# Norm row and single-chunk norms at the start, down-product loads by use, second SwiGLU by 512 columns

### Which function is being tuned?

```python
def reference(x, norm_ffn1, w_ffn1_in, w_ffn1_out, norm_mix, w_mix_in, ..., w_mix_out,
              norm_ffn2, w_ffn2_in, w_ffn2_out, norm_final):
    x = x + 0.5 * _swiglu(_rmsnorm(x, norm_ffn1), w_ffn1_in, w_ffn1_out)
    x = x + _hybrid_mixer(_rmsnorm(x, norm_mix), w_mix_in, ..., w_mix_out)
    x = x + 0.5 * _swiglu(_rmsnorm(x, norm_ffn2), w_ffn2_in, w_ffn2_out)
    return _rmsnorm(x, norm_final)

def _swiglu(h, w_in, w_out):
    gate, up = jnp.split(h @ w_in, 2, axis=-1)
    return (jax.nn.silu(gate) * up) @ w_out
```

### What does the change do?

- Start: the norm's gain row is loaded on SyncE's queue and chunk 0 of x on ScalarE's; chunk 0 is squared and rooted ahead of the copy of the spread gain; chunks 0 and 1 are normed one by one. The warm-up matmuls become 6 before the first turn and 5 between the turns of chunks 0 and 1.
- Down products of the first SwiGLU: zone and hidden loads are issued in another order, the additions S3 and S2 come two groups later, and `lo_down(2)` stands ahead of `hidden_pair`.
- The output weights of the mixer are loaded from `key_ready` 4 on instead of 6.
- Second SwiGLU: a weight tile holds half the rows of x (k 0 to 3, `front`, or k 4 to 7, `back`) and 512 columns, gate and up side by side in one bank, instead of all rows and 256 columns. The first group's front half starts once the first half of x is turned and split; the second half is turned after two of its k. The loads of the Sqrt table, a square, and the low split of tile 3 move.

The diff, without context, changes of blank lines and renames (`gate_pair` becomes `front_pair`, `gate2_ready` `front2_ready`, `up2_ready` `back2_ready`):

```diff
@@ -76,9 +76,10 @@
 LAST_BANK = 3
+FIRST_ROOTS = (slice(0, 1), slice(1, 2), slice(2, 4), slice(4, 6), slice(6, 8))
 RING2 = 5
-WARM_EARLY = 6
-WARM_LATE = 18
+WARM_SPREAD = 6
+WARM_BETWEEN = 5
 WARM_TURNED = 3
@@ -98,7 +99,7 @@
 STEPS_B = 7 * GROUPS
-S3_AT, S2_AT, S1_AT, S4_AT = GROUPS, GROUPS + 7, 2 * GROUPS + 7, 4 * GROUPS
+S3_AT, S2_AT, S1_AT, S4_AT = GROUPS + 2, GROUPS + 9, 2 * GROUPS + 9, 4 * GROUPS
 GAIN1_AT, K0_AT, GAIN2_AT = 5 * GROUPS + 3, 5 * GROUPS + 9, 6 * GROUPS + 3
@@ -272,7 +273,7 @@
         slots2 = (at_h0, at_h1, at_c, xt0, xt0 + 16 * KB)
-        w2_cols = [at(o, "w2_cols%d" % i, [P, 2, KD, PAIR], F32R) for i, o in enumerate(slots2)]
+        w2_cols = [at(o, "w2_cols%d" % i, [P, 2, KH, BANK], F32R) for i, o in enumerate(slots2)]
         w2_rows = [at(o, "w2_rows%d" % i, [P, 2, 2, D], F32R) for i, o in enumerate(slots2)]
@@ -523,7 +525,7 @@
                 else:
-                    load(base + n, w_in[g + (GROUPS if kind == "up" else 0)])
+                    load(base + n, w_in[2 * g + (kind == "back")])
@@ -568,7 +570,7 @@
-            load_x_nat(0)
+            sp.dma_start(gain_row[0:1, :], gain1_in).then_inc(gain1_loaded, 16)
             load_x_nat(1)
@@ -593,25 +595,26 @@
             load_hidden(1)
-            sp.wait_ge(products, product_a(FC - 1, 4))
-            load_zone(A21, z21, 0)
             sp.wait_ge(products, product_a(FC - 1, 5))
...
             load_hidden(2)
-            load_zone(A21, z21, 1)
             load_zone(A12, z12, 1)
...
             load_hidden(3)
+            load_zone(A12, z12, 2)
+            load_zone(A21, z21, 0)
+            load_hidden(4)
+            load_zone(A21, z21, 1)
             load_zone(A21, z21, 2)
-            load_zone(A12, z12, 2)
-            load_hidden(4)
-            for part in range(3):
-                load_zone(A22, z22, part)
+            load_zone(A22, z22, 0)
+            load_zone(A22, z22, 1)
+            load_hidden(5)
+            load_zone(A22, z22, 2)
             sp.wait_ge(evacuated, evac_base(FC))
...
                 load_x(k)
-            for n in range(5, 21):
+            for n in range(6, 21):
                 load_hidden(n)
@@ -626,7 +629,7 @@
                 load_ffn(N_FFN2, n, w2_in, w2_out)
-            sp.wait_ge(key_ready, 6)
+            sp.wait_ge(key_ready, 4)
             for i, chunk in enumerate(OUT_CHUNKS):
@@ -725,9 +728,10 @@
-            def first_roots(q):
-                act.wait_ge(first_squared, 2 * q + 2)
-                act.activation(root[:, 2 * q:2 * q + 2], x_sums[:, 2 * q:2 * q + 2], ACT.Sqrt,
+            def first_roots(n):
+                cols = FIRST_ROOTS[n]
+                act.wait_ge(first_squared, cols.stop)
+                act.activation(root[:, cols], x_sums[:, cols], ACT.Sqrt,
                                scale=1.0 / D, bias=eps[:, 0:1]).then_inc(first_root, 1)
@@ -797,29 +801,30 @@
-            act.dma_start(gain_row[0:1, :], gain1_in).then_inc(gain1_loaded, 16)
+            act.dma_start(x_nat[:, 0, :], x_in[0:P, :]).then_inc(x_nat_loaded[0], 16)
             act.wait_ge(consts_ready, 1)
             load_table(ACT.Sqrt)
+            first_square(0)
+            first_roots(0)
             act.wait_ge(gain1_spread, 1)
             copy(gain_row[:, :], unit(1)).then_inc(gain1_ready, 1)
-            first_square(0)
             first_square(1)
-            first_roots(0)
+            first_roots(1)
             w0_hi(0)
...
             first_square(3)
-            first_roots(1)
+            first_roots(2)
             x_keep(0)
...
             first_square(5)
-            first_roots(2)
+            first_roots(3)
             x_hi(1)
...
             first_square(7)
-            first_roots(3)
+            first_roots(4)
             x_hi(2)
@@ -1025,15 +1030,14 @@
                     before, g = pair_kind(n - RING2)
-                    act.wait_ge({"gate": gate2_ready, "up": up2_ready, "down": down2_ready}[before],
+                    act.wait_ge({"front": front2_ready, "back": back2_ready, "down": down2_ready}[before],
                                 g + 1)
...
-            def square_halves():
-                for half in range(2):
-                    act.wait_ge(x2_ready, half + 1)
-                    act.activation(junk[0][:, half, :], x_own[:, half * BANK:(half + 1) * BANK], ACT.Square,
-                                   accum_out=half_sums[:, half:half + 1]).then_inc(half_squared, 1)
+            def square_half(half):
+                act.wait_ge(x2_ready, half + 1)
+                act.activation(junk[0][:, half, :], x_own[:, half * BANK:(half + 1) * BANK], ACT.Square,
+                               accum_out=half_sums[:, half:half + 1]).then_inc(half_squared, 1)
@@ -1063,14 +1067,16 @@
                 split2_hi(n)
-            load_table(ACT.Sqrt)
-
-            for k in range(KD):
-                act.wait_ge(x2_turned, k // 4 + 1)
-                wait(act, xg2_split, k - 1)
-                scaled(xg2[:, HI, k, :], x2_chunk(k), vec[:, V_NORM2 + k:V_NORM2 + k + 1])\
-                    .then_inc(xg2_hi, 1)
-            square_halves()
+
+            for half in range(2):
+                for k in range(4 * half, 4 * half + 4):
+                    act.wait_ge(x2_turned, half + 1)
+                    wait(act, xg2_split, k - 1)
+                    scaled(xg2[:, HI, k, :], x2_chunk(k), vec[:, V_NORM2 + k:V_NORM2 + k + 1])\
+                        .then_inc(xg2_hi, 1)
+                if half == 0:
+                    load_table(ACT.Sqrt)
+                square_half(half)
             own_root_step(0)
@@ -1080,7 +1086,7 @@
                     act.wait_ge(hid2_ready, c - 1)
-                act.wait_ge(gate2_ready, c + 1)
+                act.wait_ge(back2_ready, c + 1)
                 act.activation(sig2[:, c % 2, :], ps[:, 4 + c % 2, 0:PAIR], ACT.Sigmoid,
@@ -1093,11 +1099,13 @@
                 kind, c = pair_kind(n)
-                if kind == "gate":
+                if kind == "front" and c > 0:
+                    hidden2_hi(c - 1)
+                if kind == "back":
                     sigmoid2(c)
-                    if c > 0:
-                        hidden2_hi(c - 1)
-                if n + AHEAD2 < 3 * GROUPS:
+                if n == 1:
+                    split2_hi(AHEAD2)
+                if 0 < n < 3 * GROUPS - AHEAD2:
                     split2_hi(n + AHEAD2)
@@ -1184,17 +1192,17 @@
-            def first_inverse(q):
-                cols = slice(2 * q, 2 * q + 2)
-                dve.wait_ge(first_squared, 2 * q + 2)
+            def first_inverse(n):
+                cols = FIRST_ROOTS[n]
+                dve.wait_ge(first_squared, cols.stop)
                 link(dve.tensor_scalar(ms[:, cols], x_sums[:, cols], 1.0 / D, EPS, ALU.mult, ALU.add))
-                dve.wait_ge(first_root, q + 1)
+                dve.wait_ge(first_root, n + 1)
                 newton_steps(root[:, cols], newton[:, cols], ms[:, cols], r_col[:, cols], first_r)
...
                     dve.wait_ge(gain1_ready, 1)
-                dve.wait_ge(first_r, c // 2 + 1)
+                dve.wait_ge(first_r, c + 1 if c < 2 else c // 2 + 2)
                 dve.scalar_tensor_tensor(out=x_nat[:, c, :], in0=x_nat[:, c, :], scalar=r_col[:, c:c + 1],
@@ -1339,18 +1347,19 @@
             x_scale(0)
+            first_inverse(1)
             x_scale(1)
...
             w0_lo(1)
-            first_inverse(1)
+            first_inverse(2)
             x_scale(2)
             x_scale(3)
-            first_inverse(2)
+            first_inverse(3)
             x_lo(1)
...
             x_scale(5)
-            first_inverse(3)
+            first_inverse(4)
             x_lo(2)
@@ -1406,11 +1415,11 @@
                 hidden_second(s)
+                if not more:
+                    lo_down(2)
                 hidden_pair(s)
...
                     lo_raw(s + 1, 5, A12)
-                else:
-                    lo_down(2)
@@ -1685,17 +1694,24 @@
             split2_lo(2)
-            split2_lo(3)
...
             dve.wait_ge(xown_taken, 1)
-            for half in range(2):
+            def x2_add(half):
                 cols = slice(half * BANK, (half + 1) * BANK)
...
                 add(x_own[:, cols], ps[:, half, :], x_own[:, cols]).then_inc(x2_ready, 1)
-            for k in range(KD):
+
+            def x2_lo(k):
                 dve.wait_ge(xg2_hi, k + 1)
...
+
+            x2_add(0)
+            x2_lo(0)
+            x2_lo(1)
+            x2_add(1)
+            for k in range(2, KD):
+                x2_lo(k)
@@ -1726,6 +1742,7 @@
             own_rms(0)
+            split2_lo(3)
             dve.wait_ge(r_tok_ready, 1)
@@ -1735,8 +1752,7 @@
                                               in1=sig2[:, s, :], op0=ALU.mult, op1=ALU.mult))
-                dve.wait_ge(up2_ready, c + 1)
-                dve.scalar_tensor_tensor(out=now, in0=ps[:, 2 + s, 0:PAIR], scalar=r_tok[:, 0:1],
```

(81 more changed lines are left out.)

### What does the profiler show before the change?

One profiled execution on the slowest core, in us unless ns is written; L12 is line 12 of the kernel. 1 busy time (PEld: TensorE's weight loads), 2 busy tenths in 40 slices (PEclk: granted clock), 3 DMA queues, 4 the chain that ended last, 5 costly groups with the idle time before them and its releaser, 6 DMA issues.

```text
span 931.5 us, 12183 instructions; the slowest of 8 cores (926.4 to 931.5 us)
## 1 busy us (share of the span) xinstructions
PE 915.1 (98%) x4736; PEld 779.5 (84%) x4736; DVE 671.6 (72%) x1000; ACT 452.7 (49%) x696; POOL 7.5 (1%) x23
## 2 busy tenths in 40 slices
PE   8999999999999999999999999999999999999997
PEld 7987888888888888888778888888889998769996
DVE  4799767676666766676548876678835866889895
ACT  5844444344443434343334443466633634687773
POOL 0000000000000000000000000000200000000000
PEclk9999999999999999999999999999999999999999
DMA  9123253653432443322998322332402420799990
GB/s 277 42 68 102 91 145 104 169 146 108 121 102 68 125 114 101 102 68 98 307 286 282 106 98 91 114 135 79 146 16 95 163 91 1 249 342 340 344 328 24
DMA packets 28442, 134.73 MB, mean 145 GB/s; under 512 B 2561, under 2 KB 2625, under 8 KB 16866
## 3 DMA queue, kind: packets, MB, share of 16 engines
q1 hardware_dynamic: 27888, 132.97, 45.4%
q0 software_dynamic: 352, 0.73, 0.2%
q10 hardware_dynamic: 146, 0.27, 0.1%
HBM read 113.25 MB, written 20.71 MB: 144 GB/s over the span
## 4 chain that ended last, share of the span: by engine, by line
PE 84%; DVE 8%; DMA 4%; ACT 2%; issue 1%; POOL 0%; SPq 0%; DVEq 0%; POOLq 0%; ACTq 0%
PE ps L1790 78%; DMA hidden<-blocks 2%; DMA raw<-hidden 1%; PE ps L2012 1%; DVE op L1133 1%; DMA zone<-in_w_out 1%; PE ps L1813 1%; DVE bt L1144 1%; DVE blocks L1127 1%; DVE xc_T L1133 1%; DVE w_cols L1133 1%; DVE pt L1133 1%; DVE blocks L1144 1%; PE ps L2076 0%; PE ps L1827 0%
## 5 line engine op out<-in xcount | busy, mean ns | idle before, releaser
L1790 PE MATMUL ps<-xc_T,op 128*128 128x512 f32 x960 | 224.5, 389 | 0.7 <-ACT part L677 0.6
L1790 PE MATMUL ps<-xc_B,op 128*128 128x512 f32 (+1 forms) x1008 | 215.3, 369 | 1.8 <-DVE xc_B L1133 1.8
L1790 PE MATMUL ps<-op,op 128*128 128x512 f32 x924 | 210.6, 389 | 3.2 <-DVE op L1133 3.2
L1790 PEld LDWEIGHTS ps<-xc_T,op 128*128 128x128 f32 x960 | 180.0, 188 | 38.9 <-ACT part L677 1.5
L1790 PEld LDWEIGHTS ps<-op,op 128*128 128x128 f32 x924 | 173.1, 188 | 40.5 <-DVE op L1133 4.5
L1790 PEld LDWEIGHTS ps<-xc_B,op 128*128 128x128 f32 x1008 | 176.3, 188 | 34.0 <-DVE xc_B L1133 2.2
L677 ACT ACTIVATE op<-raw 128x512 fp32r<-128x512 f32 x205 | 127.1, 624 | 99.2 <-PE ps L1790 89.0
L1133 DVE TENSOR_TENSOR op<-raw,op 128x512 fp32r<-128x512 f32 x205 | 139.6, 687 | 47.6 <-ACT op L677 47.4
L677 ACT ACTIVATE part<-ps 128x512 f32<-128x512 f32 x80 | 47.8, 597 | 123.3 <-PE ps L1790 123.3
L677 ACT ACTIVATE op<-zone 128x512 fp32r<-128x512 f32 x77 | 48.6, 631 | 94.2 <-PE ps L1790 91.7
L1133 DVE TENSOR_TENSOR op<-zone,op 128x512 fp32r<-128x512 f32 x77 | 53.1, 690 | 42.7 <-ACT op L677 42.7
(11 more groups left out here) (205 smaller groups left out, 935.1 us busy)
## 6 DMA issues: line engine op xcount, KB each, us to landing
raw<-in_w_in SPq DMA_DIRECT2D x43, 1024.0 KB, 14.6
raw<-hidden SPq DMA_DIRECT2D x14, 1024.0 KB, 5.2
hidden<-blocks SPq DMA_DIRECT2D x11, 1280.0 KB, 8.0
raw<-in_w_out SPq DMA_DIRECT2D x11, 1024.0 KB, 21.0
zone<-in_w_out SPq DMA_DIRECT2D x8, 1024.0 KB, 15.9
raw<-in_wm_in SPq DMA_DIRECT2D x8, 1024.0 KB, 5.0
hidden<-blocks SPq DMA_DIRECT2D x11, 512.0 KB, 3.3
raw<-hidden SPq DMA_DIRECT2D x7, 768.0 KB, 4.2
```

Source lines behind the costliest of these rows:

```text
L1790: ins = pe.matmul(dst, w_of(a, k), x_of(b, k), start=first and k == ks[0] and (a, b) == PASSES[0], stop=last and k == ks[-1] and (a, b) == ...
```

### How long did it take before?

| | before |
|---|---|
| median of 3 runs | 934.35 us (933.07 to 934.66) |
| profiled execution, its own time | 933.43 us |
| its span, core 0, the slowest | 931.5 us (all cores 926.4 to 931.5) |
| mean granted TensorE clock | 0.998 to 0.999 on all cores |
| PE busy | 915.1 us (98%) |
| DVE busy | 671.6 us (72%) |
| ACT busy | 452.7 us (49%) |
| moved by DMA | 134.73 MB, mean 145 GB/s |

### Faster or slower?

The edit saved 1.1% of the run time.

The changed kernel takes 923.89 us (923.68 to 923.94), against 934.35 us for the kernel before beside it: a ratio of 0.989, 95% interval 0.9876 to 0.9903. It is 10.5 us faster; 7.0 had been forecast, and 923.9 lies in the range.

What follows compares the result with a forecast made beforehand. TensorE was taken to set the end nearly everywhere, so only its idle time and own work count. The terms 2.1 + 2.5 + 2.8 - 0.4 + 0 = 7.0 us gave 927.3 us, 8 in 10 between 923.0 and 931.5.

Steps and rivals of the forecast that it cites:

- Start: First transposes: squaring chunk 0 before the gain's copy and norming chunks singly brings the second scaling earlier, 2.1 us saved.
- Second SwiGLU: Its groups: 24 matmuls of 512 columns take 5.50 us where 48 of 256 took 5.74; eleven groups give 2.6, perhaps 3.
- the passage: Between mixer and second SwiGLU: starting on half of x hides about 1.7 us, stalls cancel it, nothing net.
- the middle: TensorE's 3.2 us of operand waits, behind reloads, zone loads and a split, shrink under the new order: 2.5 us off.
- the strongest way to slower: Second SwiGLU: TensorE waits 1.4 us per group for sigmoid and two multiplies, giving 942 us; chance of slower 0.04.
- Last group: End of the second SwiGLU: sigmoid and both multiplies follow the merged product, 0.4 us back.
- I take 2.5 us off: Amount the forecast took off for the middle, out of 3.2 us of TensorE's waits for operands.
- nothing net: Mixer to second SwiGLU: about 1.7 us hidden by half x, offset by stalls of about 0.9 and 0.8 us.
- stalls of 0.9 us for the table load: Second SwiGLU's start: the 1.28 us table load and a square precede the second half's high parts, stalling about 0.9 us.
- 0.8 us for the moved split: Passage to the second SwiGLU: a weight split moved behind the norm was expected to stall about 0.8 us.
- Later loads have slack enough to keep it: Start: claimed that later loads would let the whole 2.1 us saving be kept.

### Why was the prediction right in sum, and which steps missed?

The main cause of the gain is TensorE's idle time and work being cut at three places, each shown by putting it back alone. With the start put back the kernel took 926.0 us (2.1 more than 923.9). With the down products' loads and the splits among them put back it took 927.3 to 929.1 us (3.4 to 5.2 more), and with their order alone 926.6 to 928.8. With the second SwiGLU and the passage to it put back it took 925.9 and 927.7 us, 3.5 us more in the trace from the mixer to the end. The largest is the order of the loads: the stage of the down products alone is 4.1 us shorter. The forecast of 7.0 us was low against 10.5: the terms of the middle and of the passage were too small, and no term was too large by more than 0.3 us.

**Second SwiGLU: the mechanism right, the size nearly.** The forecast was 2.6 to 3 us for eleven groups, by the length of 12 matmuls of 512 columns. A steady group went from 8.71 to 8.42 us; the nine steady groups gave 2.5 us together, and the first group gave nothing. In the steady groups a matmul of 512 columns comes every 228 ns (8.20 over 36), one of 256 before came every 120 (5.74 over 48). The Trainium skill, "TensorE: Matmul & The Clock Gate", section "Back-to-back issue gap", gives N/2.4 + 2.5 ns for an isolated matmul; by that the exchange of 48 matmuls of 256 for 24 of 512 saves 24 x 2.5 = 60 ns a group, an estimate. The trace saves 290 ns, so the figure for an isolated matmul does not carry over to this stream, in which each matmul has its own weight load; the same section says that there both set the spacing. VectorE kept up, as forecast, and the strongest way to slower, a wait in each group for the sigmoid and two multiplies, did not come: the steady groups stand in the chain as products and turns alone.

**Last group: right.** 0.4 us back was forecast, 0.42 measured.

**Middle: the mechanism right, the size too small.** The failing term is "I take 2.5 us off", from 3.2 us of waits. The stage gained 4.1 us. The waits vanished altogether, and a wait of the matmul row counts less than the stall: weight loads waited 4.5 us for the same operands in the kernel before, against 3.2 for matmuls. Why the waits went: in the old order a load of 1 MB of hidden rows landed 14.4 us after its issue in the kernel before (14.9 with the loads put back), behind zones issued ahead of it that are needed later; in the new order it landed after 7.7 us. That agrees with the Trainium skill, "DMA: Bandwidth & Descriptors", section "Queues, rings and completion order", by which descriptors are consumed in ring order on each DMA engine.

**Passage from mixer to second SwiGLU: wrong.** The forecast was "nothing net": 1.7 us hidden by starting on half of x, against stalls of 0.9 us for the table load and 0.8 us for the moved split (TensorE's pause was taken to begin at about 826.1 us; its last output product ends at 826.4). From own x turned to the first product the stage gained 1.3 us. The step that failed is that the moved weight split was counted as a cost alone, and that the stalls were set too high. In the kernel before VectorE was at work on low splits of weight tiles until the update of x began at 826.13 us, 6.75 us behind the first of the last sixteen output products. With one split moved behind the norm VectorE was free, waited 0.79 us for those products, and began the update 5.42 us behind the first of them. From the update to the first product it is 2.40 us after and 2.39 before, so the 1.3 us are the earlier update. This is read from the two traces: no run puts the split back alone, and how the gain divides between it and the start on half of x is not shown. Behind the first product the stall of 0.9 did not come: ScalarE was done with the first four high parts at 821.85, and the 1.28 us table load and the square ended before TensorE needed the fifth, at 824.76. Of the 0.8, 0.3 us came, as a wait of the first turn's weight load for the hidden values.

**Start: right number, wrong reason, and so luck.** The forecast was 2.1 us from norming chunks 0 and 1 one by one, all of it kept ("Later loads have slack enough to keep it"), and 2.1 us it is when the start is put back. Two misses made up for each other. The first product came 4.4 us earlier on the slowest cores, more than twice the forecast, which had put the warm-up matmuls at nothing: six of them, from 2.16 to 5.09 us, had held the spread of the gain row, which now starts at 2.69 us. With those six alone put back into the changed kernel the spread went back to 5.01 us and the first product to 15.4 to 16.9 us over the cores, from 13.5 to 15.1, about half of the gain; the other half, some 2 us, is that of the norms and the queues and has the size forecast. Yet with the six put back the kernel's 923.7 and 924.4 us did not differ from 923.9. The slack was not there: starting earlier, ScalarE waits for later chunks of x, TensorE's pause behind the second turn grows from 1.5 to 2.7 us on the slowest core, and the granted clock there is at 0.50 for some 3.5 us, so that 36 matmuls take 6.01 instead of 4.57 us. In all 2.6 of the 4.4 us go back.

The Trainium skill, "TensorE: Matmul & The Clock Gate", section "What's actually happening", names two levels, 1.2 and 2.4 GHz, with the lower one behind idleness. The traces agree on the level, as 0.50 is 1.2 GHz. On idleness they agree in the start, where, after the launch, the clock fell behind all seven pauses of 1.9 us or more; in the down products pauses of 2.1 to 2.5 us passed at a clock of 1.00. With eight matmuls put into the pause of the start the kernel took 923.0 and 923.5 us and no core read fell, but none had a late transfer in that profile, so that the filler prevents the fall is supported and not shown.

What stays open: why, with the old order of loads, the cores that come last to the down products wait 2 to 3 us and the others nearly nothing (their 1 MB hidden loads land after 13.0 to 14.9 us against 10.6 to 12.5, and in the new order after 7.5 to 8.9 on all cores, but not why the late cores get theirs later); and how much of the gain in the middle belongs to the moved split and additions.

### What carries over to other kernels?

Read how much of an earlier start is kept at a milestone well behind it, on the slowest core: here 4.4 us became 1.8 within 80 us, as a transfer that had not landed lengthened TensorE's pause and the clock fell behind it. When loads share one queue, issue them in the order of their use, and read the time from issue to landing, not the bandwidth: with the old order put back the slowest core's transfers ran at 326 GB/s from 465 to 500 us, against 324 in the changed kernel, and TensorE stalled all the same. Warm-up work ahead of something that is waited for can hold it: the six matmuls held the spread by 2.3 us. When something is moved off an engine, look also at what stood behind it there: the split that was counted as a cost had, by the trace, held the update of x.

### What did the runs show of the hardware that was not expected?

- The granted clock of TensorE can fall to 0.50 behind a pause of some 2 us, and a fall costs about 1.5 us. In the changed kernel's profile the cores with 2.1 and 2.7 us of wait behind the second turn fell (cores 6 and 2), those with 1.1 to 1.5 did not; with the second SwiGLU put back, one core fell there behind 1.9 us and one behind 2.2 us ahead of its first product, whose 48 matmuls then took 7.52 instead of 6.02 us.
- The length of the pause does not decide alone. In the down products, where the engine had run matmuls of 512 columns without transposes among them, two slowest cores fell behind waits of 2.0 us (loads and splits put back) and 1.9 us (order alone put back), and cores 2 and 3 of the kernel before did not fall behind 2.5 and 2.1 us, nor did core 5 behind 2.3 us with the order alone put back. Core 2 of the kernel before:

```profile
485.74 5.74 PE L1790 MATMUL ps<-op,op 128*128 128x512 f32 x24 [2.49 <-DVE op L1133]
```

```profile
485.00:490.00 5.00, 4.26 (x19) 3.53 (x20) 5.00 (x9) 3.19 (x6) 0.00 (x0) 1.00 1.00 331
```

- One core, in the kernel with the six warm-up matmuls put back, showed 0.50 from 9 to 14 us with a longest recorded wait of only 0.9 us there; that one is not explained.
- Cores that run the same program on the same data volumes differ by 1.6 us at the first product (13.5 to 15.1 us). The slowest core waits there for x and for weights (0.61 and 0.52 us), so that the landing of the first megabytes sets the difference is likely and not shown; before, seven of eight cores stood within 0.3 us (18.35 to 18.64).
